# A hybrid encoder block with a mixture of experts: stick-breaking cap ahead of the exponential, split cross attention, a smaller norm stage, another order in short expert items

**Trace summary.** One profiled execution on the slowest core, in us unless ns is written; L12 is line 12 of the kernel. 1 busy time (PEld: TensorE's weight loads), 2 busy tenths in 40 slices (PEclk: granted clock), 3 DMA queues, 4 the chain that ended last, 5 costly groups with the idle time before them and its releaser, 6 DMA issues. The chain is left out here.

```text
span 2668.2 us, 40362 instructions
## 1 busy us (share of the span) xinstructions
PE 2474.8 (93%) x13454; PEld 2091.5 (78%) x13455; DVE 1780.5 (67%) x2499; ACT 1518.6 (57%) x2042; POOL 318.0 (12%) x321
## 2 busy tenths in 40 slices
PE   7999979987899895999999999999999999999993
PEld 7888955536786684889888897899799899978782
DVE  6241178865304426888788887977978877879794
ACT  6201178863214312676766766766766766667674
POOL 0000033420000001021110201011011111010100
PEclk9999989998899995999999999999999999999996
DMA  8311100004210233898988989987988888899994
GB/s 268 111 48 48 32 1 1 1 1 166 86 41 0 90 111 106 290 313 254 308 267 296 313 253 303 314 264 234 349 276 259 277 284 264 253 295 320 296 319 169
DMA packets 362884, 525.48 MB, mean 197 GB/s; under 512 B 13633, under 2 KB 306498, under 8 KB 362274
## 3 DMA queue, kind: packets, MB, share of 16 engines
q1 hardware_dynamic: 351634, 485.56, 54.8%
q0 software_dynamic: 11184, 39.07, 6.2%
HBM read 485.39 MB, written 39.19 MB: 197 GB/s over the span
## 5 line engine op out<-in xcount | busy, mean ns | idle before, releaser
L1518 ACT CAST first_w_hi<-w_raw 128x2048 fp32r<-128x2048 f32 x256 | 518.4, 2048 | 51.1 <-PE ps L1929 51.1
L1891 PE MATMUL ps<-e_x_parts,first_w_hi 128*128 128x320 f32 x1824 | 477.6, 349 | 0.0
L1891 PEld LDWEIGHTS ps<-e_x_parts,first_w_hi 128*128 128x128 f32 x1824 | 343.6, 188 | 0.4
L1524 DVE TENSOR_TENSOR first_w_lo<-w_raw,first_w_hi 128x2048 fp32r<-128x2048 f32 x130 | 296.9, 2284 | 0.0
L1524 DVE TENSOR_TENSOR e_more_lo<-w_raw,first_w_hi 128x2048 fp32r<-128x2048 f32 x130 | 296.7, 2283 | 0.0
L1524 DVE TENSOR_TENSOR e_more_lo<-e_more_raw,e_more_hi 128x2048 fp32r<-128x2048 f32 x129 | 294.3, 2282 | 0.0
L1889 PE MATMUL ps<-e_x_parts,first_w_lo 128*128 128x160 f32 x1216 | 286.9, 236 | 1.2 <-DVE e_x_parts L1554 1.2
L1889 PE MATMUL ps<-e_x_parts,e_more_lo 128*128 128x160 f32 x1216 | 287.5, 236 | 0.0
L1518 ACT CAST e_more_hi<-e_more_raw 128x2048 fp32r<-128x2048 f32 x130 | 255.5, 1976 | 56.2 <-PE ps L1929 52.9
L1889 PEld LDWEIGHTS ps<-e_x_parts,first_w_lo 128*128 128x128 f32 x1216 | 234.0, 192 | 3.3 <-issue 1.8
L1889 PEld LDWEIGHTS ps<-e_x_parts,e_more_lo 128*128 128x128 f32 x1216 | 231.7, 191 | 0.0
(11 more groups left out here) (325 smaller groups left out, 5591.5 us busy)
## 6 DMA issues: line engine op xcount, KB each, us to landing
w_raw<-in_w_gate_up_dram SPq DMA_DIRECT2D x196, 1024.0 KB, 5.8
e_more_raw<-in_w_gate_up_dram SPq DMA_DIRECT2D x66, 1024.0 KB, 5.3
w_raw<-in_w_down_dram SPq DMA_DIRECT2D x64, 1024.0 KB, 6.1
e_more_raw<-in_w_down_dram SPq DMA_DIRECT2D x64, 1024.0 KB, 7.1
w_raw<-in_w_in_dram SPq DMA_DIRECT2D x12, 1024.0 KB, 5.2
w_raw<-in_w_xkv_dram SPq DMA_DIRECT2D x8, 1024.0 KB, 9.2
mix_y<-in_x_dram SPq DMA_DIRECT2D x8, 512.0 KB, 6.7
w_raw<-in_w_out_dram SPq DMA_DIRECT2D x4, 1024.0 KB, 5.0
```

Source lines behind the costliest of these rows:

```text
L1518: nc.scalar.copy(dst, src).then_inc(hi_done, 1)
L1524: nc.vector.tensor_tensor(dst, src, hi.bitcast(f32), ALU.subtract).then_inc(lo_done, 1)
L1891: last = nc.tensor.matmul(bank, w_hi[s][:, tile], xp[:, kk, :], start=False, stop=(kk == KT - 1), skip_group_check=True)
```

**Old kernel.**

- profiled execution, its own time: 2669.98 us
- its span: 2668.2 us, mean granted clock 0.966
- PE busy: 2474.8 us (93%)
- DVE busy: 1780.5 us (67%)
- ACT busy: 1518.6 us (57%)
- POOL busy: 318.0 us (12%)
- HBM traffic: 485.39 MB read, 39.19 MB written, 197 GB/s over the span

**Task.**

```python
# x: 1024 tokens x 1024, mem: 256 x 1024, 32 experts, top 4
def hybrid_mixer(h, w_in, w_conv, g_conv_out, g_sb_out, w_out):
    u, gate_b, gate_c, q, k, v = jnp.split(h @ w_in, splits, axis=-1)
    y_conv = rms_norm(short_gated_conv(u, gate_b, gate_c, w_conv), g_conv_out)   # over 512 channels
    o = stick_breaking_attention(heads(q), heads(k), heads(v))                   # 8 heads x 64
    y_sb = rms_norm(o, g_sb_out.reshape(8, 64))                                  # over each head
    return jnp.concatenate([y_conv, y_sb], axis=-1) @ w_out
# stick-breaking, strictly causal:
#   a = exp(log_sigmoid(z) + sum of log_sigmoid(-z) over the later keys),  o = a @ v
def memory_cross_attention(h, m, w_xq, w_xkv, w_xo):                             # 4 heads x 256, 256 keys
    p = softmax(q @ k.T * 256 ** -0.5);  return (p @ v) @ w_xo
def expert_block(xe, e):
    gu = xe @ w_gate_up[e] + b_gate_up[e]
    g, up = jnp.minimum(gu[:, 0::2], 7.0), jnp.clip(gu[:, 1::2], -7.0, 7.0)
    return ((up + 1.0) * g * jax.nn.sigmoid(1.702 * g)) @ w_down[e] + b_down[e]
```

**Change tried.** Five edits. (1) The convolution's norm (squares, mean over channels by a matmul with a table of 1/512, square root, reciprocal, gain) is done within the projections stage. (2) In the stick-breaking stage VectorE reads the score from PSUM and caps it at 41.0, and ScalarE then takes the exponential and ln(1 + e) one after the other; the high part is taken one step earlier in ScalarE's order. (3) The norms stage treats the heads alone and takes the inverse root by Ln and Exp on ScalarE. (4) Cross attention splits queries, keys, values and probabilities, and its products are `mm3`. (5) In short expert items the next item's rows and the last activation part come ahead of the next item's weight splits.

```diff
@@ stage_projections
+                    if n == Y_SQUARES:
+                        act.wait_ge(conv_step, 24)
+                        ...  nc.scalar.activation(squares[th][:, f, :], k.y[:, f, th * N:(th + 1) * N], ACT.Square)
+                    if n == Y_MEANS:
+                        ...  nc.scalar.activation(squares[th][:, 1, :], ps[:, th, :], ACT.Sqrt, bias=k.eps[:, 0:1])
+                    if n == Y_SCALED:   # vector, 2 halves
+                        ...  nc.vector.reciprocal(squares[th][:, 2, :], squares[th][:, 1, :])
+                        ...  nc.vector.scalar_tensor_tensor(out=here, in0=here, scalar=wc[:, 3, f:f + 1],
+                                                            in1=squares[th][:, 2, :], op0=ALU.mult, op1=ALU.mult)
+                    if n == Y_SQUARES:  # vector: three adds of 128x512 a half
+                    if n == Y_MEANS ...:  # tensor
+                        for half in range(2):
+                            pe.wait_ge(y_sums, 3 * half + 3)
+                            nc.tensor.matmul(ps[:, half, :], mean[:, :], squares[half][:, 0, :], start=True, stop=True)
@@ stage_stick, scalar
-                        act.wait_ge(z_done, i + 1)
-                        if i >= NB:
-                            act.wait_ge(sp_done, i - NB + 1)
-                        nc.scalar.activation(E[:, i % NB, c0:N], z(i)[:, c0:N], ACT.Exp).then_inc(e_done, 1)
+                        act.wait_ge(cap_done, i + 1)
+                        nc.scalar.activation(E[:, i % NB, c0:N], E[:, i % NB, c0:N], ACT.Exp).then_inc(e_done, 1)
+                        act.wait_ge(e_done, i + 1)
+                        nc.scalar.activation(E[:, i % NB, c0:N], E[:, i % NB, c0:N], ACT.Ln, bias=1.0).then_inc(l_done, 1)
                     n = i - LAG - 1   # A = Exp(z)
                     ...
-                    n = i - 1         # Ln after cap_done
-                    ...
-                    n = i - 2
+                    n = i - 1
                         act.wait_ge(sp_done, n + 1)
                         nc.scalar.copy(sp_hi(n, c0), S[:, n % NB, c0:N]).then_inc(part_hi_done, 1)
@@ stage_stick, vector
-                        dve.wait_ge(e_done, i + 1)
-                        nc.vector.tensor_scalar(E[:, i % NB, c0:N], E[:, i % NB, c0:N], 2.0 ** 60, None, ALU.min)
+                        dve.wait_ge(z_done, i + 1)
+                        if i >= NB:
+                            dve.wait_ge(sp_done, i - NB + 1)
+                        nc.vector.tensor_scalar(E[:, i % NB, c0:N], z(i)[:, c0:N], 41.0, None, ALU.min)
@@ stage_mixer_norms
-        G, R = 5, 9
+        G, R = 4, HEADS
-                for f in range(8): square(f, 0) ...; roots(0) ...; for f in range(8): square(f, 1); roots(1)
+                squares(0); copy(spread); conv_high(0); inverses(0); squares(1); inverses(1); conv_high(1)
+                # inverses: Ln(ps + eps), then Exp(-0.5 * log), both 8x512 on ScalarE
@@ stage_cross
-        qt = sb("qt", [P, KT, SEQ])
-        pt = sb("pt", [P, 2, 2, N])
+        q_hi, q_lo = sb("q_hi", [P, 2 * DIRECT, SEQ], f32r), sb("q_lo", [P, 2 * DIRECT, SEQ], f32r)
+        pt_hi, pt_lo = sb("pt_hi", [P, 2, 2, N], f32r), sb("pt_lo", [P, 2, 2, N], f32r)
-                            last = nc.tensor.matmul(ps[:, 4 + i % 2, 0:MEM], qt[:, 2 * h + d, t * P:(t + 1) * P],
-                                                    k.mk[:, 2 * h + d, :], start=(d == 0), stop=(d == 1))
+                            last = mm3(nc, ps[:, 4 + i % 2, 0:MEM], hi[:, tok], lo[:, tok], mk_hi[:, 2 * h + d, :],
+                                       mk_lo[:, 2 * h + d, :], d == 0, d == 1)
-                                last = nc.tensor.matmul(ps[:, g % 4, :], k.mv[...], pt[:, u % 2, m, :], ...)
+                                last = mm3(nc, ps[:, g % 4, :], mv_hi[:, m, c], mv_lo[:, m, c], pt_hi[:, u % 2, m, :],
+                                           pt_lo[:, u % 2, m, :], m == 0, m == 1)
-                    n = i - 2   # transposes;  n = i - 3: product with the values and its split
+                    n = i - TURN (3)   # transposes;  i - PV (5): product;  i - OUT (6): its split
+                        # VectorE also subtracts pt_lo (128x256) each step; the scaling of p goes by turns
+                        # to ScalarE (even steps) and VectorE (odd steps); the negated maximum is one operation
@@ stage_experts, short items (nb == 1)
   scalar:  ... c=3: [+ x_hi(0), x_hi(1)] split_hi(12) [- split_hi(13)]; [- x_hi(0), x_hi(1), split_hi(14), split_hi(15)]
            a_hi(3), x_hi(2), x_hi(3), [+ split_hi(13), split_hi(14), split_hi(15)], split_hi(16)
   vector:  ... c=3: [+ x_lo(0), x_lo(1)] split_lo(11) [- split_lo(12)]; [- x_lo(0), x_lo(1), split_lo(13), split_lo(14)]
            a_lo(3), x_lo(2), x_lo(3), [+ split_lo(12), split_lo(13), split_lo(14)], split_lo(15)
   tensor:  x_turn(0), x_turn(1), down(0), [- down(1)] act_turn(3), x_turn(2), x_turn(3), [+ down(1)] down(2), down(3)
```

More of the change, by code:

```diff
@@ L226, in stage_projections @@
         acc = k.k[:, 3, N:2 * N]
-        wc = sb("w_conv_t", [P, 3, 4])
+        wc = sb("w_conv_t", [P, 4, 4])
+        mean = sb("p_mean", [P, P])
+        means_made, squared, y_sums, y_means, y_roots, y_inv, y_scaled = (
+            sem(s) for s in ("p_mean_made", "y_squared", "y_sums", "y_means", "y_roots", "y_inv", "y_scaled"))
         ps = k.ps
@@ L280, in stage_projections @@
         BK = 6
+        Y_SQUARES, Y_MEANS, Y_SCALED = KV + 6, KV + 7, KV + 8
+        squares = [k.k[:, 2 * th:2 * th + 2, :].rearrange("p a (b c) -> p (a b) c", b=2) for th in range(2)]
         def evacuated(eng, g):
@@ L286, in stage_projections, with _ @@
         with nc.Block() as block:
+            @block.gpsimd
+            def _(pool):
+                nc.gpsimd.memset(mean[:, :], 1.0 / CW).then_inc(means_made, 1)
             @block.sync
@@ L308, in _ @@
                         sp.dma_start(wc[:, j, :], w_conv[0, j, :].rearrange("(f p) -> p f", p=P)).then_inc(wc_in, 16)
+                with nc.allow_non_contiguous_dma(reason="512 gains, once"):
+                    sp.dma_start(wc[:, 3, :], g_conv[0, :].rearrange("(f p) -> p f", p=P)).then_inc(wc_in, 16)
                 for t in range(4, TILES):
@@ L365, in _ @@
                         k.ring.hi(act, n + SL, w_hi[:, n % SL, :])
+                    if n == Y_SQUARES:
+                        act.wait_ge(conv_step, 24)
+                        for th in range(2):
+                            for f in range(4):
+                                evacuated(act, index[("b", f, th)])
+                                nc.scalar.activation(squares[th][:, f, :], k.y[:, f, th * N:(th + 1) * N], ACT.Square
+                                                     ).then_inc(squared, 1)
+                    if n == Y_MEANS:
+                        for th in range(2):
+                            act.wait_ge(y_means, th + 1)
+                            nc.scalar.activation(squares[th][:, 1, :], ps[:, th, :], ACT.Sqrt, bias=k.eps[:, 0:1]
+                                                 ).then_inc(y_roots, 1)
             @block.vector
@@ L385, in _ @@
                         norm.dve_lo(dve, TILES - 1)
-                        dve.wait_ge(wc_in, 48)
+                        dve.wait_ge(wc_in, 64)
+                    if n == Y_SCALED:
+                        for th in range(2):
+                            dve.wait_ge(y_roots, th + 1)
+                            nc.vector.reciprocal(squares[th][:, 2, :], squares[th][:, 1, :]).then_inc(y_inv, 1)
+                        for th in range(2):
+                            dve.wait_ge(y_inv, th + 1)
+                            for f in range(4):
+                                here = k.y[:, f, th * N:(th + 1) * N]
+                                nc.vector.scalar_tensor_tensor(out=here, in0=here, scalar=wc[:, 3, f:f + 1],
+                                                               in1=squares[th][:, 2, :], op0=ALU.mult, op1=ALU.mult
+                                                               ).then_inc(y_scaled, 1)
+                        dve.wait_ge(y_scaled, 8)
                     while g < len(groups) and groups[g][0] == n:
@@ L420, in _ @@
                         k.ring.lo(dve, n + SL, w_hi[:, n % SL, :], w_lo[:, n % SL, :])
+                    if n == Y_SQUARES:
+                        for th in range(2):
+                            parts_of = squares[th]
+                            for step_, (a, b) in enumerate(((0, 1), (2, 3), (0, 2))):
+                                dve.wait_ge(squared, 4 * th + max(a, b) + 1)
+                                if step_ == 2:
+                                    dve.wait_ge(y_sums, 3 * th + 2)
+                                nc.vector.tensor_tensor(parts_of[:, a, :], parts_of[:, a, :], parts_of[:, b, :], ALU.add
+                                                        ).then_inc(y_sums, 1)
             @block.tensor
@@ L437, in _ @@
```

(148 more changed lines are left out.)

216 lines of the change are left out of this document (128 added, 88 removed).

**Forecast.** TensorE was taken to bound nearly every stage touched, so each edit is worth only the TensorE time or wait removed. 2670 - 8 - 11 + 2 - 9 - 14 = 2630 us, 2606 to 2652 in 8 cases of 10.

**Outcome.** Change in run time: +2.0%.

The changed kernel takes 2722.34 us (median of 4 runs, 2721.72 to 2728.24) against 2670.19 us before: ratio 1.0199, 95% interval 1.0181 to 1.0216. It is 2.0% slower, where 1.5% faster was forecast.

The account below looks back on a forecast made before the run.

Parts of the forecast that it names:

- Stick-breaking, 8 us off: Stick-breaking stage: cap from PSUM relieves VectorE and saves one hand-over, but TensorE's work stays and idles little; 8 us less.
- The 22 us taken off VectorE: Stick-breaking, 48 wide steps: cap at 1144 ns, operation from PSUM 679 ns, so VectorE loses some 0.45 us a step.
- The strongest slower way that was named: Exp and Ln waits, experts' late splits, cross-attention splits eating its gain: about 2681 us; chance slower by over 0.2%: 0.03.
- Norms, 11 us off: Norms stage, about 40 us with no engine full: half of squares, sums and scalings go, leaving 29 us; 11 less.
- Projections, 2 us more: Projections stage: the moved norm adds two f32 matmuls, where ScalarE and VectorE have room; 2 us more.
- Cross attention, 9 us off: Cross attention, TensorE nearly full: three f32r passes are shorter than one f32 product, despite more splits; 9 of 83 us less.
- Short expert items, 14 us off: 13 short expert items: new order takes away most of TensorE's 17.3 and 6.9 us waits; 14 us less.
- The feared waits for splits: Short expert items: VectorE is almost full, so part of the waits taken away returns as waits for splits; no separate size.

**Why the prediction was wrong.**

The forecast was a sum of one term for each edit, 2670 - 8 - 11 + 2 - 9 - 14 = 2630 us, with a range of 2606 to 2652; the headings below name the terms, "off" being what was to be gained.

**The main cause.** The kernel was slower because of one of the five edits, the stick-breaking one. With it the cap waits for the score, Exp for the cap, Ln and the finished weights of an earlier step (the exponential of its summed score) follow, and only the weights free the PSUM bank for the next score: a chain of 3.33 us in a 512-wide step, where TensorE needs 2.65. The stretch from the first to the last cap grew from 204.3 to 272.9 us, by 42.1 us in the 48 wide steps and by 26.5 in the 48 narrower ones, where the chain was not added up. With this stage alone put back the kernel took 2647.69 us; with ScalarE's finished weights moved ahead of Exp and Ln, all else as changed, 2654.83 us; with the bank given back one step earlier, 2657.51 us; the changed kernel takes 2722.34. So what costs is that the bank comes back too late for its next use, and not the work.

**Stick-breaking, 8 us off: the step that failed.** The prediction said that TensorE's work stays, that its idle time is a tenth at most, and that the chain from score to sum has one hand-over less. All three are true and none was the question. It compared busy times of engines and counted hand-overs in the chain of one step; it did not follow the ring from a bank's release to its next release through each engine's program order. Before, Exp read PSUM straight after the score and the weights came right behind it; they were done 0.5 us before the next score. The change put one VectorE operation (0.73 us from its start to that of Exp) and Ln (0.53 us to the weights) between them. The term was +68.6 us between the caps, not -8.

**The 22 us taken off VectorE.** The prediction held that the cap would get some 0.45 us shorter in each wide step by reading PSUM. It did get shorter, 1192 ns to 692 ns over all wide steps. But most of the 1192 was waiting for GpSimd, not work: with the old stage and the four other edits, in the two wide steps where no addition of GpSimd was under way when the cap began (363.18 and 365.43 us), the cap from SBUF took 0.43 us, less than the 0.69 from PSUM. And with the pace restored by moving the weights ahead, VectorE is busy 175.4 of 206 us, as before (176.2 of 204): the subtraction now meets GpSimd's addition and takes 1107 ns for 678. In that order the saving was worth nothing; the kernel took 2654.83 us, 7.1 more than with the old stage (1.6 of it between the caps, 5.0 in the norms).

**The strongest slower way that was named.** It had three parts. First, Exp and Ln back to back were to make ScalarE wait for its own result, at 10 us. That wait is small: Ln starts 0.66 us after Exp (410.66 and 411.32 us), and where the weights, which do not need Exp's result, come behind Exp, they start 0.53 us after it (413.33 and 413.86 us in the kernel with Ln moved behind the weights). So it is 0.13 of the 3.33 us, and the same pair stands in the kernel of 2654.83 us. Ln costs as a link of the ring ahead of the weights, which this part did not name. Second, the experts' late splits were to hold up the next item; that did not come. Third, the cross attention was to gain nothing; that came, and worse.

**Norms, 11 us off.** Right: with half of the squares, sums and scalings gone, 57.7 us became 47.3. The same stage took other times behind other forms of the stick-breaking stage, and they follow the granted clock within the norms (2.4 GHz in part of the stretch, 1.2 in the rest): 43.5 us at a mean of 0.72 behind the old stage, 45.4 at 0.66 behind the slowest one, 47.3 at 0.64 in the changed kernel, 48.5 at 0.62 with the weights first, and 48.5 at 0.61 with the bank back earlier. The eight spreading matmuls of the first half took 3.88 us in the first of these and 6.50 in the changed kernel. It is not the slow stage in front that takes the 4 us, for the two longest came behind stages with the pace restored; what sets the clock here stays open.

**Projections, 2 us more.** Right, for the convolution's norm that was moved there: the first rounding of the next stage starts 2.7 us later.

**Cross attention, 9 us off: the second step that failed.** The prediction took three f32r passes to be shorter than one f32 product on a TensorE that was full. Wrong in sign: 10.8 us more. TensorE's work fell, as argued: busy 57.8 of 75 us, against 60.2 of 65. But as its share says, the stage was no longer bound by it. What the prediction named as "more splits" for ScalarE and VectorE does not fill them (41.0 and 44.4 of 75 us); they come in lumps between the maxima. Doing the product and its split in two portions gave 5.3 us back between the first and the last turn of the probabilities (76.0 to 70.7 us, 65.9 before); doing the low part of the probabilities a step later gave nothing (76.6 us). The granted clock was 1.00 before, 0.91 in the changed kernel (0.91 too with the old stick-breaking stage) and 0.98 with the two portions, so how much of the 5.3 us is the clock, and what the rest of the loss is, is not settled.

**Short expert items, 14 us off.** Right, a little small: 17.2 us. Both of TensorE's waits in the 13 short items, 17.3 us for the last activation part and 6.9 us for the rows, are gone. The feared waits for splits did not come: TensorE's weight loads waited 22.9 us for the low parts of the weights before and 3.0 us after.

So 2670.2 + 2.7 + 68.6 - 10.4 + 10.8 - 2.6 - 17.2 = 2722.1 us. Two terms failed, both in stages where the argument stopped at the busy share of the fullest engine. The first was worth 77 us against its forecast, the second 20.

**What to carry to other kernels.**

In a software pipeline with few buffers, follow each buffer from its release to its next release, through the program order of every engine on the way, and add the start-to-start times: if that is more for one step than the fullest engine needs, it sets the pace. An operation moved to another engine, or ahead in an order, has to be priced in each ring that it lies in; here the same operations took 206, 273 or 291 us by ScalarE's order alone (weights first; Exp, Ln, weights; Exp, weights, Ln). Where a step is bound by such a ring, the release goes first in the engine's order, or the distance in steps is made larger.

**What the runs showed of the hardware.**

VectorE and GpSimd wait for each other where their operands lie in SBUF. Before, the wide cap from SBUF to SBUF took up to 1511 ns (mean 1192) and GpSimd's addition 1631; with the cap from PSUM, it took 692. In the kernel with the weights first the wait went to VectorE's subtraction with two SBUF operands, mean 1107 ns, up to 1.70 us at 446.46 us, with the addition at 1286. The maximum of one PSUM and one SBUF operand had a mean of 677 to 692 ns in the changed kernel, the one before and the four other forms of this stage. The lines of two such meetings, the addition and the cap before, and the addition and the subtraction with the weights first:

```profile
442.77 1.67 POOL L587 TENSOR_TENSOR stick_later<-stick_later,stick_sp 128x512 f32<-128x512 f32 x1 [0.97 <-DVE stick_sp L705]
443.21 1.51 DVE L696 TENSOR_SCALAR stick_e<-stick_e 128x512 f32<-128x512 f32 x1
...
398.69 1.29 POOL L638 TENSOR_TENSOR stick_later<-stick_later,stick_sp 128x512 f32<-128x512 f32 x1 [1.35 <-PE ps L677]
399.01 1.52 DVE L759 TENSOR_TENSOR act_lo<-stick_sp,act_hi 128x512 fp32r<-128x512 f32 x1
```

The cap ends 0.28 us after the addition, the subtraction 0.55 us after it, and so in every wide step where the addition of 512 columns came first, whether the subtraction took 1.10 or 1.70 us: VectorE's operation is not slowed, it waits for the addition's end. The Trainium skill, "SBUF — State Buffer", section "SBUF: two separate sides", says that VectorE and GpSimd share a pair of ports as an exclusive lock, taken on VectorE's side by operations in a two-port mode or with two SBUF inputs, and that the later one is blocked; the fixed distances of 0.28 and 0.55 us agree.

A gap that returns in each step led to the cause: on TensorE before the score, 0.41 us at 409.16 and at 412.49 us, released by the weights, as were 105.3 us of its weight loads' waits in 86 places. The Trainium skill, "Perfetto Trace Analysis", section "Optimization Strategy", calls such consistent bubbles a possible sign of too few SBUF or PSUM buffers. The trace agrees in that the wait was for a PSUM bank; but six banks were enough with another order (206.4 us) or with each bank given back one step earlier (212.0 us).

The granted clock followed the waits: 0.90 on average in the stick-breaking stretch of the changed kernel and 0.89 with ScalarE's old order, against 0.98 to 0.99 in the four kernels at 204 to 212 us. The step of 3.33 us was read at 1.00, so the clock is not its cause; what it added in the windows at a lower clock was not measured by itself.
